# Gates of a gated linear recurrence from logarithms and exponentials on ScalarE in place of reciprocals on VectorE

## What was changed

With u = exp(-x), each sigmoid 1 / (1 + u) is computed as exp(-ln(1 + u)). The logarithm of the forget gate, lb + (1 - lb) / (1 + u) = (1 + lb u) / (1 + u), is ln(1 + lb u) - ln(1 + u). The key, 1 - forget, is (1 - lb) u sigmoid. A head then has no reciprocal of 128 x 1024, four logarithms for one, three exponentials more, and three minima (`bound_t`, `bound_g`) that hold u at 1e30 or under. The tile `ho` also serves as `top` for the second logarithm. The order of work on ScalarE and VectorE inside a head changes with it. At the start `log_f(0), decays(0)` becomes a chain of six steps between the two engines.

```diff
-                def log_f(h):
+                def ln_f(h):
+                    act.wait_ge(s_cl, h + 1)
+                    act.activation(kend[:, :], uf[:, h % 2], ACT.Ln, bias=1.0).then_inc(s_ln, 1)
+                    if h >= 2:
+                        act.wait_ge(s_hst, 16 * (h - 1))
+                    act.activation(top[:, :], uf[:, h % 2], ACT.Ln, scale=lb[:, h:h + 1], bias=1.0).then_inc(s_ln, 1)
+                def ln_q(h):
+                    act.activation(uq[:, h % 2], uq[:, h % 2], ACT.Ln, bias=1.0).then_inc(s_ln, 1)
+                def ln_g(h):
+                    act.wait_ge(s_cg, h + 1)
+                    act.activation(ug[:, :, :], ug[:, :, :], ACT.Ln, bias=1.0).then_inc(s_lg, 1)
+                def sigmoid_q(h):
+                    act.wait_ge(s_ln, 3 * h + 3)
+                    act.activation(uq[:, h % 2], uq[:, h % 2], ACT.Exp, scale=-1.0).then_inc(s_sq, 1)
+                def sigmoid_f(h):
                     act.wait_ge(s_f, h + 1)
-                    act.activation(kend[:, :], kend[:, :], ACT.Ln).then_inc(s_lf, 1)
+                    act.activation(kend[:, :], kend[:, :], ACT.Exp, scale=-1.0).then_inc(s_sf, 1)
+                def sigmoid_g(h):
+                    act.wait_ge(s_lg, h + 1)
+                    act.activation(ug[:, :, :], ug[:, :, :], ACT.Exp, scale=-1.0).then_inc(s_sg, 1)
...
-                    for l in range(2, LEVELS):
-                        factor(l, h)
-                        units(*(COPY_AFTER if more else COPY_LAST)[l])
...
-                        if l == 4 and more:
-                            log_f(h + 1)
-                            if h < GH - 2:
-                                split_t(h + 2)
...
+                    factor(4, h)
+                    if more:
+                        units(3, 4)
+                        factor(5, h)
+                        ln_f(h + 1)
+                        units(5)
+                        ln_q(h + 1)
+                        ln_g(h)
+                        units(6)
+                        sigmoid_q(h + 1)
+                        sigmoid_f(h + 1)
+                        units(7)
+                        sigmoid_g(h)
+                        factor(6, h)
+                        units(8)
+                        if h < GH - 2:
+                            split_t(h + 2)
+                        units(9)
+                    else:
+                        units(2)
+                        factor(5, h)
+                        ln_g(h)
+                        sigmoid_g(h)
+                        units(3)
+                        factor(6, h)
...
-                log_f(0)
+                ln_f(0)
+                ln_q(0)
+                sigmoid_q(0)
+                sigmoid_f(0)
                 decays(0)
...
-                def sigmoid_f(h):
-                    dve.wait_ge(s_pje, h * UNITS + 2)
-                    u = uf[:, h % 2]
-                    v.then(dve.tensor_scalar(u, u, 1.0, None, ALU.add))
-                    v.did(dve.reciprocal(u, u))
+                def bound_t(h):
+                    dve.wait_ge(s_pje, h * UNITS + 4)
+                    dve.tensor_scalar(uf[:, h % 2], uf[:, h % 2], FAR, None, ALU.min)
+                    v.then(dve.tensor_scalar(uq[:, h % 2], uq[:, h % 2], FAR, None, ALU.min))
+                    dve.nop().then_inc(s_cl, 1)
+                def log_f(h):
+                    dve.wait_ge(s_ln, 3 * h + 2)
+                    dve.tensor_tensor(top[:, :], top[:, :], kend[:, :], ALU.subtract).then_inc(s_f, 1)

                 def gates(h):
-                    q, u, k = xq(h), uf[:, h % 2], uq[:, h % 2]
-                    dve.wait_ge(s_pje, h * UNITS + 4)
-                    v.then(dve.tensor_scalar(k, k, 1.0, None, ALU.add))
-                    v.then(dve.reciprocal(k, k))
+                    q, k = xq(h), uq[:, h % 2]
+                    dve.wait_ge(s_sq, h + 1)
                     v.then(dve.tensor_tensor(q, q, k, ALU.mult))
-                    v.then(dve.tensor_scalar(kend[:, :], u, oml[:, h:h + 1], lb[:, h:h + 1], ALU.mult, ALU.add))
-                    v.then(dve.tensor_scalar(k, kend[:, :], -1.0, 1.0, ALU.mult, ALU.add))
-                    dve.nop().then_inc(s_f, 1)
+                    dve.wait_ge(s_sf, h + 1)
+                    v.then(dve.scalar_tensor_tensor(k, uf[:, h % 2], oml[:, h:h + 1], kend[:, :], ALU.mult, ALU.mult))

                 def running_sums(h):
-                    dve.wait_ge(s_lf, h + 1)
-                    v.then(dve.tensor_tensor_scan(cum, reset[:, :], kend[:, :], 0.0, ALU.mult, ALU.add))
+                    dve.wait_ge(s_f, h + 1)
+                    v.then(dve.tensor_tensor_scan(cum, reset[:, :], top[:, :], 0.0, ALU.mult, ALU.add))
...
+                def bound_g(h):
+                    dve.wait_ge(s_ug, h + 1)
+                    dve.tensor_scalar(ug[:, :, :], ug[:, :, :], FAR, None, ALU.min).then_inc(s_cg, 1)
+
                 def output_gate(h):
-                    dve.wait_ge(s_ug, h + 1)
-                    v.then(dve.tensor_scalar(g, g, 1.0, None, ALU.add))
-                    v.then(dve.reciprocal(g, g))
+                    dve.wait_ge(s_sg, h + 1)
                     v.then(dve.tensor_tensor(g, g, xv(h)[:, :, DK:], ALU.mult))
...
-                    if more:
-                        sigmoid_f(h + 1)
-                    else:
-                        output_gate(h)
                     take_scores(1, h)
-                    if not more:
-                        squares(0)
                     exponents(5, h)
+                    bound_g(h)
                     factors(4, h)
                     if more:
-                        gates(h + 1)
+                        bound_t(h + 1)
                     else:
+                        squares(0)
                         log_gates()
                     take_scores(2, h)
-                    if not more:
-                        squares(1)
                     exponents(6, h)
                     factors(5, h)
                     if more:
+                        log_f(h + 1)
+                    else:
+                        squares(1)
                         output_gate(h)
                     take_scores(3, h)
                     if not more:
                         squares(2)
+                    if more:
+                        gates(h + 1)
+                        running_sums(h + 1)
+                        output_gate(h)
                     factors(6, h)
-                    if more:
-                        running_sums(h + 1)
-                    else:
+                    if not more:
                         tile_sums()
...
-                sigmoid_f(0)
+                bound_t(0)
+                log_f(0)
                 gates(0)
                 running_sums(0)
```

More of the change, by code:

```diff
@@ L512, in hgrn @@
         s_v, s_a = sem("h_v"), sem("h_a")
-        s_f, s_lf, s_dk, s_ek, s_ec = (sem(f"h_{n}") for n in ("f", "lf", "dk", "ek", "ec"))
+        s_f, s_dk, s_ek, s_ec = (sem(f"h_{n}") for n in ("f", "dk", "ek", "ec"))
+        s_cl, s_ln, s_sq, s_sf, s_cg, s_lg, s_sg = (sem(f"h_{n}") for n in ("cl", "ln", "sq", "sf", "cg", "lg", "sg"))
+        top = ho[:, :, :].rearrange("p t n -> p (t n)")
         s_d, s_x, s_l = (sem(f"h_{n}") for n in ("d", "x", "l"))
@@ L647, in head @@
                         round_stage(act, c, 2 * GH)
-                    for l in range(2, LEVELS):
-                        factor(l, h)
-                        units(*(COPY_AFTER if more else COPY_LAST)[l])
[L651 to L655, removed]
-                        if l == 4 and more:
-                            log_f(h + 1)
-                            if h < GH - 2:
-                                split_t(h + 2)
[L660 to L664, removed]
+                    factor(2, h)
@@ new lines, in head @@
+                    units(*((1,) if more else (0,)))
+                    factor(3, h)
+                    units(*((2,) if more else (1,)))
+                    act.wait_ge(s_pje, (h + 1) * UNITS)
+                    if h:
+                        act.wait_ge(s_oe, h)
+                    act.activation(ug[:, :, :], xv(h)[:, :, DK:], ACT.Exp, scale=-1.0).then_inc(s_ug, 1)
+                    factor(4, h)
[23 more added lines that the diff above has]
+                        factor(6, h)
+                        act.wait_ge(s_ab, 1)
+                        act.activation(ab[:, :, :], ab[:, :, :], ACT.Exp, scale=-1.0).then_inc(s_abx, 1)
+                        act.wait_ge(s_abx, 1)
+                        act.activation(ab[:, :, :], ab[:, :, :], ACT.Ln, bias=1.0).then_inc(s_abx, 1)
+                        units(4, 5)
@@ L1044 @@
 UNIT_LAST = [(0,), (1,), (2,), (3,), (4,), (5,), ()]
-COPY_LAST = {2: (0,), 3: (1,), 4: (2,), 5: (3,), 6: (4, 5)}
-COPY_AFTER = {2: (1,), 3: (2,), 4: (3, 4), 5: (5, 6), 6: (7, 8, 9)}
 LB = 4
```

## What the kernel has to compute

```python
lb = lower_bounds[l].reshape(HGRN_HEADS, 1, HGRN_EXPAND)
forget = lb + (1 - lb) * jax.nn.sigmoid(split_heads(hf, HGRN_HEADS).astype(f32))
ho = hgrn2_chunkwise(jax.nn.silu(split_heads(hq, HGRN_HEADS).astype(f32)), 1 - forget,
                     split_heads(hi, HGRN_HEADS).astype(f32), jnp.log(forget))
ho = rms_norm(ho, hgrn_out_g[l].reshape(HGRN_HEADS, 1, HGRN_HEAD_V)) * jax.nn.silu(split_heads(hg, HGRN_HEADS).astype(f32))

def hgrn2_chunkwise(q, k, v, log_f):   # the step over chunks
    cum = jnp.cumsum(gc, axis=2)
    diff = jnp.where(tri, cum[:, :, :, None, :] - cum[:, :, None, :, :], -jnp.inf)
    scores = jnp.einsum('bhtk,bhtsk,bhsk->bhts', qc, jnp.exp(diff), kc)
    out = jnp.einsum('bhts,bhsv->bhtv', scores, vc) + jnp.einsum('bhtk,bhkv->bhtv', qc * jnp.exp(cum), state)
    last = cum[:, :, -1:, :]
    state = jnp.exp(last[:, :, 0, :])[..., None] * state + jnp.einsum('bhsk,bhsv->bhkv', kc * jnp.exp(last - cum), vc)
```

## Baseline

| | |
|---|---|
| median of 3 runs | 1489.46 us (1485.96 to 1490.52) |
| the profiled execution: its time, its span | 1489.2 us, 1487.6 us |
| PE busy | 1268.5 us (85%) |
| DVE (VectorE) busy | 943.1 us (63%) |
| ACT (ScalarE) busy | 578.7 us (39%) |
| POOL (GpSimd) busy | 157.2 us (11%) |
| granted TensorE clock, mean | 0.883 |

### Its profile

The page is one execution under the profiler, slowest core; times in us unless marked ns, Lnnn a source line. Parts: engine busy times, 40 slices in busy tenths (PEclk is TensorE's granted clock), DMA queues, the critical chain, the costliest instruction groups (busy, mean ns, idle before and its releaser), DMA issues. The chain is left out here.

```text
span 1487.6 us, 19217 instructions
## 1 busy us (share of the span) xinstructions
PE 1268.5 (85%) x6615; PEld 1066.2 (72%) x6616; DVE 943.1 (63%) x1294; ACT 578.7 (39%) x864; POOL 157.2 (11%) x151
## 2 busy tenths in 40 slices
PE   5497797978597999899998689954999999999994
PEld 2296786878596878778775468854787888888883
DVE  6648878897943565456574434446886665666883
ACT  4424243323133353344443212211765444444671
POOL 0121111100100000000000000000132122111221
PEclk9798998998798979979855589975899999999997
DMA  8321110110203121012112223225898797677894
GB/s 325 88 57 29 29 43 19 33 35 0 57 1 113 58 71 51 35 58 100 57 57 71 65 80 136 103 85 192 314 361 264 236 372 235 226 228 229 288 327 99
DMA packets 106775, 194.47 MB, mean 131 GB/s; under 512 B 8120, under 2 KB 40912, under 8 KB 106720
## 3 DMA queue, kind: packets, MB, share of 16 engines
q1 hardware_dynamic: 99312, 166.98, 32.1%
q0 software_dynamic: 7408, 26.74, 7.2%
HBM read 171.15 MB, written 22.56 MB: 130 GB/s over the span
## 5 line engine op out<-in xcount | busy, mean ns | idle before, releaser
L202 PE MATMUL ps<-wh,hTh 128*128 128x384 f32 x256 | 93.3, 365 | 30.0 <-DVE ss L1237 16.2
L1368 PE MATMUL ps<-kT,qT 66*128 66x512 f32 (+2 forms) x192 | 99.1, 644 | 0.8 <-ACT qT L1177 0.8
L933 PE MATMUL ps<-wh,hTh 128*128 128x256 f32 (+1 forms) x256 | 76.7, 299 | 26.7 <-ACT raw L597 26.7
L1735 DVE TENSOR_TENSOR low_g<-raw_g,high_g 128x1024 fp32r<-128x1024 f32 x64 | 74.1, 1221 | 25.3 <-ACT high_g L1730 24.5
L1395 PE MATMUL ps<-raw,pT 128*128 128x64 f32 x576 | 89.7, 316 | 0.0
L203 PE MATMUL ps<-wl,hTh 128*128 128x384 f32 x256 | 89.1, 348 | 0.0
L1395 PEld LDWEIGHTS ps<-raw,pT 128*128 128x128 f32 x576 | 89.1, 239 | 0.0
L204 PE MATMUL ps<-wh,hTl 128*128 128x384 f32 x256 | 88.8, 347 | 0.0
L1315 DVE TENSOR_TENSOR ps<-ps,causal 128x128 f32<-128x128 f32 x64 | 19.2, 300 | 108.4 <-PE ps L1368 105.3
L1735 DVE TENSOR_TENSOR low_d<-raw_d,high_d 128x1024 fp32r<-128x1024 f32 x64 | 74.1, 1221 | 17.7 <-ACT high_d L1730 17.7
L2150 PE MATMUL ps<-high_d,ah 128*128 128x512 f32 x184 | 75.3, 409 | 7.0 <-DVE low_d L1735 7.0
(11 more groups left out here) (369 smaller groups left out, 3258.9 us busy)
## 6 DMA issues: line engine op xcount, KB each, us to landing
raw_g<-in_w_gate_dram SPq DMA_DIRECT2D x16, 2048.0 KB, 10.1
raw_u<-in_w_up_dram SPq DMA_DIRECT2D x16, 2048.0 KB, 11.4
raw_d<-in_w_down_dram SPq DMA_DIRECT2D x16, 2048.0 KB, 14.6
wada<-in_w_ada_dram SPq DMA_DIRECT2D x10, 2048.0 KB, 17.5
wraw<-in_w_in_dram SPq DMA_DIRECT2D x28, 512.0 KB, 5.4
xt<-in_x_dram SPq DMA_DIRECT2D x4, 1024.0 KB, 7.8
wraw<-in_w_out_dram SPq DMA_DIRECT2D x8, 512.0 KB, 3.9
oxt<-in_x_dram SPq DMA_DIRECT2D x8, 512.0 KB
```

The source lines that it names most:

```text
L202: pe.matmul(out, c["hTh"][:, k, tile], wh, start=(k == 0), stop=False)
L933: pe.matmul(out, sh, mh, start=first, stop=False)
L1368: last = pe.matmul(scores(i)[:, n0:n1], qT[:, i * P:(i + 1) * P], kT[:, n0:n1], start=True, stop=True)
L1735: dve.tensor_tensor(chunk(low[part], j), chunk(raw[part], j), chunk(high[part], j).bitcast(F32), ALU.subtract).then_inc(s_lo[part], 1)
```

## Timing with the edit

The changed kernel takes 1453.76 us (median of 4 runs, 1450.6 to 1455.15) against 1488.89 us before (4 runs).

A forecast was written before the change was run, and what follows sets the result against it. It took TensorE's waits for ScalarE's copies, held up by VectorE's reciprocals, as the bound of heads 0 to 2, with TensorE setting the pace afterwards. 30 - 6 - 6.5 + 5.5 = 23 us won, so 1466 us, between 1454 and 1479.

The forecast's parts named there:

- the 26.7 us: Heads 0 to 2: TensorE's waits for ScalarE's late copy of projection unit 5, taken as won in full, 26.7 us.
- The term that failed: Heads 0 to 2 together: waits and heads' ends won, less delayed copies, forecast as 24 us faster.
- 3 from the heads' ends: End of heads 0 to 2, where VectorE is late for the last scores: 1 us a head won.
- The 6 us for late copies: Heads 0 to 2: ScalarE's added passes hold up a few copies, 2 us a head given back, 6 us.
- The start: Before head 0, where nothing overlaps: the longer chain to the keys loses about 6.5 us.
- The last head: Last head: removing the output gate's reciprocal brings a projection unit forward 9 us, less 3.5 us: 5.5 us won.
- the 9 us that were forecast: Last head: without the output gate's reciprocal ahead of the sums, the waiting projection unit comes 9 us earlier.
- The 3.5 us that the next sums were to give back: Last head: the next units' sums, now behind the exponentials, give back 3.5 us.
- The other side: Heads 0 to 2: ScalarE's longer queue delays copies of units 5 to 7 by 10 us a head; 1496 us; slower 0.04.

## Review

### Why the prediction was right in direction and too small

**Main cause.** In heads 0 to 2 VectorE's own work set the pace: from a head's start until its last scores were out it had gaps of over 0.3 us for only 4.9, 3.2 and 1.3 us in all. The change takes about 18.6 us of it away in each head: three reciprocals of 6.55 us and passes of 3.6 us go, passes of 4.6 us come. The three heads fell from 251.2 to 217.7 us. With 60.6 us of spare reciprocals put back on VectorE in the changed kernel (the change had taken 55.8), all else left as the change has it, they took 250.2 us again. With the reciprocals kept and only ScalarE's logarithm moved behind the projection's copies, they took 244.3 us. So it is VectorE's time, and not ScalarE's order, that was won; this move of the order alone was worth 7 us.

**Where the gain of the heads was read.** The prediction took the 26.7 us in which TensorE waited for ScalarE's late copies as won. They went in full. But it named the wait as if it were the price. It was only the place where VectorE's time showed: when the logarithm was moved alone, with the reciprocals kept, this wait went too, and 18.9 us of waits for VectorE came ahead of the score products. Removing the reciprocals removed both. That the whole 26.7 us could count is because VectorE lost more, 55.8 us in the three heads, than TensorE had been idle.

**The term that failed.** For heads 0 to 2 the prediction had 24 us (26.7 from the stall, 3 from the heads' ends, less 6 for copies that ScalarE's longer queue would delay). Measured were 33.5 us: 26.7 from the stall and 8.2 from TensorE's shorter work, less 1.4 for its other waits. The step that failed is this sum, in three places; the first two made the forecast 14.2 us too small, and the third made it 4.4 us too large:

- The 6 us for late copies never came. ScalarE does about 24 us more work in all, and no wait of TensorE for a projection copy is left; in head 1 units 5, 6 and 7 are copied at 240.5, 243.3 and 246.9 us, and TensorE goes on without a gap.
- TensorE's work itself became shorter, which the prediction had no term for. Idle time fell by 25.3 us (37.9 to 12.6 us), the heads by 33.5 us; the difference is 8.2 us. Behind each stall of 7.3 to 10.6 us the kernel before ran unit 7 at a granted clock of 0.50 to 0.63, near or at 1.2 GHz: from its first matmul to its copy 5.0, 5.5 and 5.2 us went by, where a unit at the clock of 1.00 takes 3.1 us. That is about 6.3 us of the 8.2 us. The changed kernel has no stall there and runs on at 2.4 GHz. Some of the rest lies at the start of head 0: behind its wait for the keys TensorE ran at 0.50 from 119.7 to about 125 us in the kernel before, and from 127.5 to about 130.5 us in the changed one. By an estimate from these times that is 1.2 us; what then is left is open.
- The other waits were to fall by 3 us and rose by 1.4 us (11.2 to 12.6 us). In heads 0 and 1 GpSimd's subtraction for the next weights now runs beside VectorE's output gate, and passes of 1.23 and 0.69 us took 3.28 and 2.77 us; TensorE then waited 4.2 us ahead of the last products of these two heads in place of 2.5; in head 2, without this overlap, 1.0 in place of 2.1. With this subtraction moved behind the last unit the passes took 1.23 us again and the two heads were 3.4 us shorter each.

The two passes read both their inputs from SBUF. The Trainium skill (SBUF — State Buffer, "Who interferes with whom") says that such a VectorE instruction contends with a GpSimd instruction that reads SBUF, and that the order of issue decides which of two blocks. The trace agrees: 3.28 against 1.23 us for the same pass with and without GpSimd's work beside it, and each of GpSimd's two subtractions took 3.4 us there and 2.4 us where it was moved to.

**The clock behind the stalls had no price of its own while VectorE set the pace.** I held that the half clock behind the stalls had cost the kernel before 5 to 9 us. With the stalls filled by 60 spare matmuls the clock stood at 1.00 behind two of the three stalls and at 0.72 behind the other (0.63, 0.50 and 0.52 before), and the kernel took the same time (0.9996, 0.9979 to 1.0014): TensorE's wait for VectorE at the scores grew from 0.7 to 5.2 us. At the ends of the heads, where VectorE waits for TensorE's last products, the clock does have a price: VectorE's wait there was 4.68 us with the clock at 1.00 and 6.11 us with it at 0.60 or 0.61, and in that run one head won these 1.4 us and another lost them. The 8.2 us count only together with VectorE's shorter work, which makes TensorE the one that sets the pace: in the changed kernel it has no gap over 0.4 us from 195.6 to 263.2 us, which is most of head 1.

**The start was right.** The loss was forecast at 6.5 us, as more of the chain between the two engines has nothing to overlap with. From the copy of the last unit to the keys 7.45 us became 14.39 us: 6.9 us.

**The last head was right in its mechanism and 3 us short.** The sum of squares that frees the projection's bank stood behind the output gate's reciprocal. TensorE's wait for it fell from 11.9 to 3.1 us, the 9 us that were forecast. The 3.5 us that the next sums were to give back came to 0.3 us: a new wait of 2.2 us came, and an old one of 1.9 us went. The head became 8.7 us shorter against the 5.5 us forecast; the term for the next sums is the one that was too large.

**The other side did not come near.** It was that ScalarE's longer queue delays the copies of units 5 to 7 by 10 us a head. In the changed kernel TensorE waits for none of them. The rival asked of ScalarE a load that it did not have: in the kernel before it was busy 28.51 of the 80 us from 215 to 295 us, and in the rest it waited, longer for TensorE (32.2 us) than for VectorE (20.7 us).

### What to carry to other kernels

Where engine A waits for B, and B sat idle for C, the wait alone does not price the change: here moving it away won 7 us, and shortening C's work won 33.5. Work out the stage's time under each engine's own limit, before and after the change: the gain is the distance from the old limit to the next one. Take that next limit at the clock that the engine will have then; a TensorE that ran slow behind its stalls, as here, looks fuller in the profile than it will be. And when work leaves an engine, look which other engine's passes now fall beside what stays.

### What the runs showed of the hardware

A VectorE reciprocal of 128 x 1024 in fp32 took 6.55 us against 0.69 us for an addition of an immediate, and two of 128 x 512 in PSUM took 6.7 us. A logarithm or exponential of 128 x 1024 on ScalarE took 1.06 us, 1.13 us with a scale from SBUF. So 1 / (1 + u), by a logarithm and an exponential, cost 2.1 us of ScalarE and a table load of 1.28 us at each change of function, where VectorE took 7.2 us. A VectorE product of 128 x 1024 with both inputs in SBUF took 3.28 us beside a subtraction on GpSimd, and 1.23 us alone. Not expected was how well the granted clock was held: with 7.1 us of spare matmuls and a stall of 1.55 us left, the window behind it stood at 1.00, and with 3.44 us left at 0.72.
